# Half an expert's weights to a place of their own, weights by feature block, row 2 fed in parts, and three reorderings

## The edit

The gate-up weights are laid out by feature block first, with gate and up next to each other, and the down weights by output half first, so that a part of either is one run of memory per partition. One half (1 MB) of the gate-up weights of expert 4, the first of row 2, gets a place of its own (early_half, over mixer_gate's second half and residual_term), and is loaded ahead of row 0. The freed place in row 2's ring takes that half of expert 8 (row 4) in its stead. Expert 5's first half comes in two quarters, the first as soon as row 0 has used a quarter, and row 2's down weights come in two output halves. gate_difference moves into moe_gate's second half to make room; what used that as scratch moves to mixer_gate's second half. The first gather of a layer starts with the tiles whose table is written; in the pooling layer the mean squares of the norm before the experts and one scaling come earlier in VectorE's and ScalarE's order; and the first panel of an attention layer behind layer 0 waits for two gathers.

```diff
@@ -98,8 +98,8 @@
 def expert_layouts(inputs):
 
     both = np.stack([np.asarray(inputs["moe_w_" + n]) for n in ("gate", "up")], axis=2)
-    both = both.reshape(DEPTH, EXPERTS, 2, 2, KD // 2, 128, FE).transpose(3, 0, 1, 5, 2, 4, 6)
-    down = np.asarray(inputs["moe_w_down"]).reshape(DEPTH, EXPERTS, 2, 128, D).transpose(0, 1, 3, 2, 4)
+    both = both.reshape(DEPTH, EXPERTS, 2, 2, KD // 2, 128, FE).transpose(3, 0, 1, 5, 4, 2, 6)
+    down = np.asarray(inputs["moe_w_down"]).reshape(DEPTH, EXPERTS, 2, 128, 2, D // 2).transpose(0, 1, 3, 4, 2, 5)
     return {"gate_up_halves": np.ascontiguousarray(both).reshape(2, DEPTH, EXPERTS, 128, KD * FE),
             "down_rows": np.ascontiguousarray(down).reshape(DEPTH, EXPERTS, 128, 2 * D)}
 
...
@@ -135,9 +135,9 @@
     x = keep("x", [TILES, D])
     ring_at = top[0]
     panel = [keep(f"panel{i}", [KD, 512]) for i in range(4)]
-    gu_ring = [place(f"gate_up_weights{i}", [2, 2, KD // 2, FE], at=ring_at + i * size([KD, 512]))[0] for i in range(4)]
+    gu_ring = [place(f"gate_up_weights{i}", [2, KD // 2, 2, FE], at=ring_at + i * size([KD, 512]))[0] for i in range(4)]
     dn_at = top[0]
-    dn_ring = [keep(f"down_weights{i}", [2, D]) for i in range(4)]
+    dn_ring = [keep(f"down_weights{i}", [2, 2, D // 2]) for i in range(4)]
     dn2_at = dn_at + 2 * size([2, D])
     ada_ring = panel[2:4] + [place("ada_panel_third", [KD, 512], at=dn_at)[0]]
     gate_at = top[0]
...
@@ -228,13 +228,15 @@
     (hlo, hhi), _ = region(("h_lo", [TILES, D], R), ("h_hi", [TILES, D], R), start=mix0)
     (silu, act, actT), small_end = region(("silu", [FE]), ("act", [FE]), ("actT", [2, SLOTS]), start=small_at)
     assert small_end <= small_at + size([3 * FE])
-    (gdiff, grow), _ = region(("gate_difference", [D]), ("gate_of_slot", [D]), start=gate_at)
+    (grow, early_half), early_end = region(("gate_of_slot", [D]), ("early_half", [KD // 2, 2, FE]), start=gate_at)
+    assert early_end <= tmp_at + size([2, 512])
+    gdiff = moe_gate[:, 1, :]
     uprod = lpart[:, 0:UNITS * EXPERTS].rearrange("p (u e) -> p u e", e=EXPERTS)
 
     (ring,), hg_end = region(("hT_gathered", [RING, 2, 2 * SLOTS]))
     assert hg_end <= base + size([TILES, D])
     blocks = ring[:].rearrange("p (b s) c n -> p b (s c n)", b=3)
-    hgt, hg_alone, more_table = ybuf[:, 1, :], moe_gate[:, 1, :].rearrange("p (k s) -> p k s", k=KD), moe_gate[:, 1, 0:T]
+    hgt, hg_alone, more_table = ybuf[:, 1, :], gate_bc[:, 1, :].rearrange("p (k s) -> p k s", k=KD), gate_bc[:, 1, 0:T]
     (ofin,), _ = region(("y_final", [TILES, D]), start=mix0)
     y_rows = nc.dram_tensor("y_by_slot", (EXPERTS * CAP + 128, D), F, kind="Internal").ap()
     gate_rows = nc.dram_tensor("gate_rows", (2, 2, D), F, kind="Internal").ap()
...
@@ -431,13 +433,36 @@
 
     rows_of = lambda l, q: PAIRS // 2 * l + q // 2
 
-    def load_half(sp, l, e, slot, half, landed):
-
-        sp.dma_start(gu_ring[slot][:, half], at_e(gu_w[half], l, e).rearrange("p (a k f) -> p a k f", a=2, f=FE))\
-            .then_inc(sem(landed), 16)
+    def load_half(sp, l, e, slot, half, landed, by=16):
+
+        sp.dma_start(gu_ring[slot][:, half], at_e(gu_w[half], l, e).rearrange("p (k a f) -> p k a f", a=2, f=FE))\
+            .then_inc(sem(landed), by)
+
+    def load_early_half(sp, l):
+
+        sp.wait_ge(sem("mix_added"), 5 * (l + 1))
+        sp.wait_ge(sem("last_added"), l + 1)
+        sp.dma_start(early_half[:], gu_w[0][l, 4].rearrange("p (k a f) -> p k a f", a=2, f=FE)).then_inc(sem("early_landed"), 16)
+
+    def load_second_row(sp, l, before):
+
+        ks = KD // 4
+        w = gu_w[0][l, 5].rearrange("p (k a f) -> p k a f", a=2, f=FE)
+        for part, (free, n, landed, by) in enumerate((("row_quarter", l + 1, "quarter_landed", 16), ("row_gateup_half", before, "gu00_landed", 32))):
+            sp.wait_ge(sem(free), n)
+            sp.dma_start(gu_ring[GU_OF[0][1]][:, 0, ks * part:ks * part + ks], w[:, ks * part:ks * part + ks]).then_inc(sem(landed), by)
+        load_half(sp, l, 8, GU_OF[0][0], 0, "fourth_landed")
+        sp.wait_ge(sem("row_gateup"), before)
+        for s in range(2):
+            load_half(sp, l, 4 + s, GU_OF[0][s], 1, "gu01_landed")
+        for half in range(2):
+            sp.wait_ge(sem("row_down"), 2 * before - 1 + half)
+            for s in range(2):
+                sp.dma_start(dn_ring[DN_OF[0][s]][:, half], dn_w[l, 4 + s].rearrange("p (h c n) -> p h c n", h=2, c=2)[:, half])\
+                    .then_inc(sem("dn0_landed" if half else "down_half_landed"), 16)
 
     def load_down(sp, l, e, slot, landed):
-        sp.dma_start(dn_ring[slot][:], at_e(dn_w, l, e).rearrange("p (c n) -> p c n", n=D)).then_inc(sem(landed), 16)
+        sp.dma_start(dn_ring[slot][:], at_e(dn_w, l, e).rearrange("p (h c n) -> p h c n", h=2, c=2)).then_inc(sem(landed), 16)
 
     def load_row(sp, l, q, e0, e1, ready=(None, None)):
 
...
@@ -458,11 +483,11 @@
         for half in range(2):
             sp.wait_ge(sem(("row_gateup_half", "row_gateup")[half]), before)
             for i, e in enumerate(experts):
-                sp.dma_start(gu_ring[GU_OF[0][i]][:, half], at_e(gu_w[half], l, e).rearrange("p (a k f) -> p a k f", a=2, f=FE))\
+                sp.dma_start(gu_ring[GU_OF[0][i]][:, half], at_e(gu_w[half], l, e).rearrange("p (k a f) -> p k a f", a=2, f=FE))\
                     .then_inc(sem(f"rest_gu{half}_landed"), 32 // n)
         sp.wait_ge(sem("row_down"), 2 * before)
         for i, e in enumerate(experts):
-            sp.dma_start(dn_ring[DN_OF[0][i]][:], at_e(dn_w, l, e).rearrange("p (c n) -> p c n", n=D))\
+            sp.dma_start(dn_ring[DN_OF[0][i]][:], at_e(dn_w, l, e).rearrange("p (h c n) -> p h c n", h=2, c=2))\
                 .then_inc(sem("rest_dn_landed"), 32 // n)
 
     @block.sync
...
@@ -539,6 +564,8 @@
                 sp.wait_ge(sem("row_gateup_half"), ROWS * l)
                 atleast(sp, "o_gateup", sum(passes))
                 sp.wait_ge(*released(f - 2))
+                if l % 3 == 0:
+                    sp.wait_ge(sem("y_gathered1"), 16 * l)
                 load_first_half(sp, f, l, 0)
                 sp.wait_ge(sem("row_gateup"), ROWS * l)
                 sp.wait_ge(sem("y_gathered1"), 16 * l)
...
@@ -594,10 +621,17 @@
             load_row(sp, l, 1, 2, 3, tuple(released(last[s]) if s in last else (sem("ada_product"), STATIC_ADA)
                                            for s in range(2)))
             load_row_down(sp, l, 1, 2, 3)
+            load_early_half(sp, l)
             for q in range(2, PAIRS):
                 before = ROWS * l + q - 1
+                if q == 2:
+                    load_second_row(sp, l, before)
+                    continue
                 for half in range(2):
                     sp.wait_ge(sem(("row_gateup_half", "row_gateup")[half]), before)
+                    if q == 4 and half == 0:
+                        load_half(sp, l, 2 * q + 1, GU_OF[0][1], half, "gu00_landed", 32)
+                        continue
                     for s in range(2):
                         load_half(sp, l, 2 * q + s, GU_OF[q % 2][s], half, f"gu{q % 2}{half}_landed")
                 sp.wait_ge(sem("row_down"), 2 * before)
...
@@ -1262,6 +1296,24 @@
             last = PE.transpose(ps[half][:, k * 128:(k + 1) * 128], hgt[:, at:at + 128], ident)
         return last
 
+    def pe_first_piece(pe, l):
+
+        pe.wait_ge(sem("h_hi"), 2 * TILES * (l + 1))
+        if l:
+            pe.wait_ge(sem("row_hg_act"), half_count(l, 0, 0) - 1)
+        for n, part in enumerate((hhi, hlo)):
+            for t in range(TILES):
+                if n:
+                    pe.wait_ge(sem("h_lo"), 2 * TILES * l + t + 1)
+                elif t < TILES - 1:
+                    pe.wait_ge(sem("first_P"), (TILES - 1) * l + t + 1)
+                else:
+                    pe.wait_ge(sem("row_P"), P_count(l, 0))
+                for kk in range(2):
+                    last = PE.matmul(ps[0][:, 2 * SLOTS * kk:2 * SLOTS * (kk + 1)], part[:, t, kk * 128:(kk + 1) * 128], Pm[:, t, :],
+                                     start=t + n + kk == 0, stop=t * n * kk == TILES - 1)
+        last.then_inc(sem("row_gather"), 1)
+
     def pe_piece(pe, l, g, c):
 
         if c == 0:
...
@@ -1289,12 +1341,13 @@
         g, r = (DUOS, 0) if q == PAIRS else divmod(q, 2)
         return piece_place(g, k // 2)[:, k % 2, r * SLOTS:(r + 1) * SLOTS]
 
-    def pe_gateup(pe, hT_of, k, tiles):
+    def pe_gateup(pe, hT_of, k, tiles, early=False):
 
         width = 128 // len(tiles)
         for s, w in enumerate(tiles):
             last = PE.matmul(ps[2][width * s:width * s + width, :], hT_of(k)[:, width * s:width * s + width],
-                             gu_ring[w][:, 2 * k // KD, :, k % (KD // 2), :], start=k == 0, stop=k == KD - 1)
+                             early_half[:, k] if early and s == 0 and k < KD // 2 else gu_ring[w][:, 2 * k // KD, k % (KD // 2)],
+                             start=k == 0, stop=k == KD - 1)
```

(43 more changed lines are left out.)

## The computation

```python
def _moe(h, w_rg, b_rg, w_re, b_re, w_gate, w_up, w_down):
    ...
    pg = jax.nn.softmax((t @ w_rg + b_rg).astype(jnp.float32), axis=-1)
    p_top, g_idx = lax.top_k(pg, 1)
    ...
    pe_top, e_idx = lax.top_k(pe, TOP_K_IN_GROUP)
    w = p_top * pe_top / jnp.sum(pe_top, axis=-1, keepdims=True)
    ...
    hg = jnp.einsum('td,edf->tef', t, w_gate)
    hu = jnp.einsum('td,edf->tef', t, w_up)
    act = jax.nn.silu(hg) * hu * gates[:, :, None].astype(t.dtype)
    y = jnp.einsum('tef,efd->td', act, w_down)
```

```python
for i in range(DEPTH):          # reference(), shortened
    ...
    hp = _modulate(_rmsnorm(xp, norm1[i]), mp[0], mp[1])
    yp = mixer(hp)              # _attn_*, _pool_mixer or _retention_mixer; the same for xs
    xp = xp + mp[2] * yp
    hp = _modulate(_rmsnorm(xp, norm2[i]), mp[3], mp[4])
    xp = xp + mp[5] * _moe(hp, *moe_args)
```

## Where the time went without the edit

| what | value |
| --- | --- |
| time, median of 3 | 1464.27 us (1463.71 to 1472.55) |
| profiled execution: its own time, its span | 1466.04 us, 1464.2 us |
| TensorE matmul busy | 1378.8 us (94%), x6817 |
| VectorE, ScalarE busy | 745.6 us (51%), 306.2 us (21%) |
| mean granted TensorE clock | 0.990 |
| DMA, weight queue (q1) | 374.92 MB, 65.7% of 16 engines |
| gate-up matmuls (L1296) | 256.5 us x1280, 8.3 us idle before them, for their weights |
| down matmuls (L1310) | 131.5 us x640 |

### Profiler output for the unedited kernel

One profiled execution on the slowest core, in us unless ns is written; L12 is line 12 of the kernel. 1 busy time (PEld: TensorE's weight loads), 2 busy tenths in 40 slices (PEclk: granted clock), 3 DMA queues, 4 the chain that ended last, 5 costly groups with the idle time before them and its releaser, 6 DMA issues. The chain is left out here.

```text
span 1464.2 us, 18323 instructions
## 1 busy us (share of the span) xinstructions
PE 1378.8 (94%) x6817; PEld 740.2 (51%) x6817; DVE 745.6 (51%) x1860; ACT 306.2 (21%) x697; POOL 93.0 (6%) x102
## 2 busy tenths in 40 slices
PE   5998999999989998999999999999998899999995
PEld 2335545544455443556666666446443346464442
DVE  1154363654536544766667666216543657146444
ACT  2104404110142001611111111013100306141111
POOL 0000011000120001000000000100001110110003
PEclk9999999999999999999999999999999999999998
DMA  9988986899698997845555655247999941037995
GB/s 377 406 337 334 421 322 253 335 424 421 262 393 325 424 423 265 285 148 171 165 163 177 186 174 185 106 182 300 408 422 417 352 159 65 19 154 320 423 423 199
DMA packets 122245, 414.56 MB, mean 283 GB/s; under 512 B 7248, under 2 KB 63408, under 8 KB 86576
## 3 DMA queue, kind: packets, MB, share of 16 engines
q1 hardware_dynamic: 106784, 374.92, 65.7%
q10 hardware_dynamic: 11920, 25.94, 4.6%
q0 software_dynamic: 3456, 12.58, 2.4%
HBM read 391.89 MB, written 21.53 MB: 282 GB/s over the span
## 5 line engine op out<-in xcount | busy, mean ns | idle before, releaser
L1296 PE MATMUL bank<-gate_up_weights,hT_gathered 128*64 128x512 f32 (+1 forms) x1280 | 256.5, 599 | 8.3 <-DMA gate_up_weights<-in_gate_up_halves 8.3
L1296 PEld LDWEIGHTS bank<-gate_up_weights,hT_gathered 128*64 128x64 f32 (+1 forms) x1280 | 81.6, 132 | 175.2 <-issue 166.2
L1098 PE MATMUL bank<-panel,hT 128*128 128x512 f32 x384 | 166.3, 592 | 0.6 <-DVE hT L1527 0.6
L1310 PE MATMUL bank<-down_weights,actT 128*64 128x512 f32 (+1 forms) x640 | 131.5, 598 | 2.1 <-ACT actT L2669 1.9
L1819 DVE SCALAR_TENSOR_TENSOR ada_sums<-panel,cond_columns,ada_sums 128x384 f32<-128x384 f32 x224 | 121.1, 610 | 0.0
L1098 PEld LDWEIGHTS bank<-panel,hT 128*128 128x128 f32 x384 | 72.8, 190 | 88.7 <-issue 87.9
L2663 ACT ACTIVATE silu<-bank 128x256 f32<-128x256 f32 x36 | 13.9, 386 | 397.1 <-PE bank L1296 397.1
L1283 PE MATMUL bank<-P,h_hi 128*128 128x256 f32 (+1 forms) x480 | 89.0, 295 | 2.1 <-DVE P L2102 2.1
L751 PE MATMUL bank<-panel,oT 128*128 128x512 f32 x192 | 84.3, 595 | 1.3 <-ACT oT L2510 0.7
L1283 PE MATMUL bank<-P,h_lo 128*128 128x256 f32 (+1 forms) x480 | 83.7, 284 | 0.0
L1283 PEld LDWEIGHTS bank<-P,h_hi 128*128 128x128 f32 x480 | 68.5, 193 | 29.7 <-issue 22.7
(11 more groups left out here) (407 smaller groups left out, 1835.1 us busy)
## 6 DMA issues: line engine op xcount, KB each, us to landing
gate_up_weights<-in_gate_up_halves SPq DMA_DIRECT2D x134, 1024.0 KB, 14.4
down_weights<-in_down_rows SPq DMA_DIRECT2D x67, 1024.0 KB, 15.2
panel<-in_ada_panels SPq DMA_DIRECT2D x54, 1024.0 KB
panel<-in_w_ada SPq DMA_DIRECT2D x16, 1536.0 KB
ada_panel_third<-in_ada_panels SPq DMA_DIRECT2D x18, 1024.0 KB
y_by_slot<-y_rows ACTq DMA_DIRECT2D x32, 512.0 KB, 8.0
panel<-in_ret_w_in SPq DMA_DIRECT2D x15, 1024.0 KB
panel<-in_attn_w_qkv SPq DMA_DIRECT2D x4, 2048.0 KB
```

Of the source, the lines that this page charges most:

```text
L1098: last = PE.matmul(ps[t][:], hT[:, k, t * 128:(t + 1) * 128], panel[f % 2][:, k, :], start=k == 0, stop=k == KD - 1)
L1296: last = PE.matmul(ps[2][width * s:width * s + width, :], hT_of(k)[:, width * s:width * s + width], gu_ring[w][:, 2 * k // KD, :, k % (KD ...
L1310: last = PE.matmul(ps[6 + half][width * s:width * s + width, :], actT[:, c, width * s:width * s + width], dn_ring[w][:, c, half * 512:half ...
```

## On the chip

The kernel now needs 0.83% less time.

| what | before | after |
| --- | --- | --- |
| time, median of 11 runs each, taken together | 1468.73 us (1463.65 to 1475.10) | 1456.28 us (1454.19 to 1460.37) |
| ratio after to before, 95% interval | | 0.9917 (0.9901 to 0.9933) |
| profiled execution: its own time, its span | | 1454.33 us, 1452.5 us |
| TensorE matmul busy | | 1377.5 us (95%), x6817 |
| gate-up matmuls, idle before them for weights | | 1.1 us, for 8.3 us |

By the ratio the kernel got 0.83% faster, 12.2 us of 1468.73 (9.8 to 14.5 by its interval); between the two profiled spans it is 11.7 us. TensorE does the same 6817 matmuls in the same busy time within 1.3 us, so over the whole span nearly all of what left is idle time.

The account below looks back on a forecast made before the run. The prediction took TensorE (94% busy) to bound the kernel, with DMA as close in the expert rows; 7 + 2 + 1.5, about 10 us off, gave 1454 us, 8 in 10 between 1448 and 1462.

Parts of the forecast that it names:

- The mechanism: Expert rows: 1 MB per layer loaded before them and row 2's transfer started earlier cover TensorE's waits for full DMA engines.
- Loads: Expert rows, four layers: 7 us off the 8.3 us that TensorE waits as it catches up with the DMA engines.
- The head start: Expert rows: 1 MB loaded early (2.5 us) and a transfer begun a quarter product earlier (1.7 us), about 4 us per layer.
- First gather: Start of each layer's gather: four hi matmuls move under the table writes, about 0.5 us per layer, 2 us in all.
- Pooling layer: Pooling layer: mean squares and ScalarE's scaling brought forward take 1.5 us off 4.5 us of waits for x_scaled_mid.
- the last tile's chain: Pooling layer: it remains after the reordering, so only 1.5 us of the 4.5 us of waits was taken.
- The way to slower: Layer 3's first panel waits for two gathers, split loads share one in-order queue: some 10 us a time, 1480 us.

## Looking back

### Why the prediction was right, and where it was not

**The main cause.** The expert rows had been short of weights at the end of each layer, and half an expert's weights (1 MB per layer) in a place of its own, loaded before row 0, closed most of the gap. The four stretches of rows (one per layer, from row 0's first gate-up to the transposition of the rest row) shrank from 119.38, 120.08, 124.77 and 118.96 us to 117.92, 117.93, 119.26 and 117.92: 10.2 of the 11.7 us between the two profiles. With that half alone put back to its old place, 6.6 us of it were lost again (118.55, 119.30, 122.96 and 118.78 us), and the kernel took 1459.95 us (ratio 0.9928, 0.9908 to 0.9947), in four runs at a slightly higher granted clock (0.988 to 0.992, for 0.985 to 0.991). With the loads changed and none of the reorderings, the stretches kept all of the gain, and the kernel was 0.66% faster than before (ratio 0.9934, 0.9915 to 0.9954). Of the 3.6 us that stayed away when the half was put back, 1.7 us are one fall of TensorE's clock (below); no run takes the other 1.9 us apart into the earlier quarter, the split loads and the layout.

**The result against the forecast.** Forecast were 1454 us, 10 us less than the 1464.27 us of three runs, between 1448 and 1462. Measured were 1456.28 us and a ratio of 0.9917 (0.9901 to 0.9933), 12.2 us less than the kernel before, whose median over eleven runs is 1468.73 us. The start was 4.5 us too low and the gain 2 us too small, and these errors offset each other; that the forecast came within 2.3 us of the measured time is in part luck. The mechanism held. Of the terms, the rows gave 10.2 us for 7, the first gathers 2.3 for 2 and the pooling layer 0.55 for 1.5; the stretches that the sum did not have gave 1.3 us the other way.

**Loads, 7 us forecast, 10.2 us found.** The term was priced by the 8.3 us that TensorE waited for gate-up weights, of which 7 us were to go. That step held: these waits fell by 7.2 us, to 1.1, and TensorE's idle time in the four stretches by 7.3. The term put at nothing what the matmuls take longer behind such waits, and their busy time in the stretches fell by 2.9 us. 1.70 us of that stand in layer 2, in the rest row (the ninth, for tokens that found no slot). Behind a wait of 2.10 us there the granted clock fell to 0.50 (the lower level, 1.2 of 2.4 GHz), and 32 matmuls took 5.34 us instead of 3.64. The other 1.2 us are some 0.2 us for each of the five waits that went. In the kernel before, the stretches from 1126 us:

```profile
1126.00:1127.80 1.80, 0.00 (x0) 0.02 (x1) 0.00 (x0) 0.00 (x0) 0.00 (x0) 1.00 1.04 435
1127.80:1129.00 1.20, 1.19 (x8) 0.43 (x12) 0.00 (x0) 0.00 (x0) 0.00 (x0) 0.67 1.02 427
1129.00:1130.00 1.00, 1.00 (x9) 0.32 (x5) 0.00 (x0) 0.00 (x0) 0.00 (x0) 0.50 0.95 399
```

The 32 matmuls, with the wait ahead of them in brackets, before and after:

```profile
1127.81 5.34 PE L1296 MATMUL bank<-gate_up_weights,hT_gathered 128*32 128x512 f32 x32 [2.10 <-DMA gate_up_weights<-in_gate_up_halves]
```

```profile
1120.64 3.64 PE L1348 MATMUL bank<-gate_up_weights,hT_gathered 128*32 128x512 f32 x32 [1.15 <-DMA gate_up_weights<-in_gate_up_halves]
```

TensorE stood still with the DMA engines full (the first row holds 1.80 us of the 2.10), went on at full clock, and the clock fell within the next 1.20 us (0.67 on average). The Trainium skill, on the page "TensorE: Matmul & The Clock Gate" (section "HAM oscillation — how this bites in real kernels"), describes a wait for a transfer that leaves the products behind it at the lower clock. This trace agrees in the main, with 1.70 us for one such fall, though the first products still ran at the higher one. The wait alone does not decide it: with the half put back, TensorE waited 2.45 us at the same place, and the clock stayed up.

**The head start, "about 4 us per layer".** The sum took 2.5 us for the megabyte and 1.7 us for a transfer begun a quarter of a product earlier. That quarter is 0.5 MB, 1.2 us at 421 GB/s. With the quarter taken away and the early half kept, layers 0, 1 and 3 stayed at 117.92 us and only layer 2 grew, by 0.42 us. So the quarter adds little here beside the early half. Nor are bytes the whole matter: with that megabyte not loaded at all, and no place added, layers 0 and 1 won only 0.63 and 0.80 us, for 1.46 and 2.15 with the full change. The place counts: it lets the queue work while both ring places are full. In layer 1 the DMA share in the first 9 us of row 0 rose from 0.48 to 0.81. No run fills the added place late, so the place and its early load are not told apart.

**First gather, 2 us forecast as 0.5 us per layer.** In layers 1 to 3 the way from the first rank matmul (the first that ranks a layer's tokens) to row 0 shrank by 0.25, 0.23 and 0.04 us only (8.77 to 8.52, 8.73 to 8.50, 8.88 to 8.84). The wait did go, from 2.1 to 0.3 us, but the first piece of the gather then took longer: in layer 1 it was 1.78 us from its first matmul to the next piece's, where it had been 1.54. That the tables, which come one by one, pace it is likely and not shown. In layer 0 the way shrank by 1.74 us, 10.22 to 8.48, and most of that is the clock; so that all four layers together gave 2.3 us, close to the 2 forecast, is luck. In the kernel before:

```profile
254.74:257.53 2.79, 2.25 (x15) 1.80 (x15) 2.50 (x7) 0.91 (x1) 0.00 (x0) 1.00 1.02 423
257.53:258.20 0.67, 0.67 (x4) 0.67 (x5) 0.67 (x2) 0.00 (x0) 0.00 (x0) 0.72 0.97 403
258.20:260.60 2.40, 2.40 (x13) 2.40 (x13) 1.91 (x5) 0.33 (x1) 0.00 (x0) 0.50 1.03 430
```

In the changed kernel the clock held:

```profile
254.73:256.94 2.21, 2.21 (x15) 1.83 (x15) 1.92 (x5) 0.90 (x1) 0.00 (x0) 1.00 1.01 423
256.94:261.00 4.06, 4.06 (x32) 3.84 (x32) 3.64 (x9) 0.60 (x1) 0.00 (x0) 1.00 1.02 426
```

That the reordering holds it is not shown: with the reorderings alone the clock fell at this very place all the same (9.67 us).

**Pooling layer, 1.5 us forecast, 0.55 us found** (61.08 to 60.53 us from the end of layer 0's rows to layer 1's first rank matmul). The term was priced by 4.5 us of waits for x_scaled_mid, of which only 3.1 stood in this layer; the longest of them went from 2.86 to 2.27 us. The forecast held that the last tile's chain sets a limit; no run takes that chain apart. Three other kernels with the new order took 59.61 to 60.85 us for this way, two without it 61.05 and 61.20. The first gather and this order were worth 0.3% (1466.95 us, ratio 0.9970, 0.9951 to 0.9990) when they were made alone.

**The way to slower did not come about.** It was that layer 3's first panel, held back for two gathers, and the split loads in one queue would each cost TensorE some 10 us. The panel was waited for, 2.2 us; yet the way from the end of layer 2's rows to layer 3's first rank matmul was 176.50 us for 177.44 before. Row 2 never waited: it began 13.73 us behind row 1 in every kernel. Whether the wait for the gathers itself helps was not tried alone; with the half expert put back and that wait kept, TensorE did not wait for the panel, and the way took 174.17 us.

**What went the other way.** Between layers 1 and 2 the changed kernel's profile is 3.0 us longer. First the kernel before, then the changed one:

```profile
574.27:1000.65 426.38, 418.17 (x1606) 251.22 (x1607) 250.40 (x590) 89.56 (x178) 20.08 (x22) 1.00 0.56 187
```

```profile
568.11:997.53 429.42, 419.88 (x1606) 253.07 (x1606) 250.85 (x590) 89.50 (x178) 19.52 (x22) 1.00 0.56 186
```

The same 1606 matmuls were busy 1.7 us longer, as much as a fall of the clock took there (0.72 on average from 618 to 624 us, 0.28 of 6 us). TensorE was also idle 1.3 us longer, 1.2 of it in waits for y_rows, the rows' outputs, at the start of the next layer. The five other kernels took 430 to 432 us for this way, two of them without the changed loads, and TensorE was busy for 421.3 to 422.8 us of it; so the profile of before was the short one, and the 3.0 us are not put down to the change. That is argued from these stretches; no run isolates it.

### What to carry to other kernels

Price a stream of equal rows by the length of its whole stretch against the floor that undisturbed rows set (here 117.92 us), and not by the listed waits alone: these forecast the idle time well (7.2 of 8.3 us went), and left out 2.9 us that the matmuls took longer, 1.70 of it by one fall of the clock. Where transfers are full at the end of a stretch and stand still at its start, look for memory that is free just then, for one more place to load into; a place added and filled ahead counted for more here than fewer bytes or an earlier release. A wait removed on paper gives only what the work behind it doesn't take back: in layer 1 the gather began 0.6 us sooner and ended 0.25 us sooner.

### What the runs showed of the hardware

The places at which the clock falls differ between the profiles of these kernels, also where their programs are the same. In layer 2's rest row the granted clock fell to 0.50 behind a wait of 2.10 us in the kernel before, and behind one of 2.08 us in the kernel with the reorderings alone. With the early half put back, TensorE waited 2.45 us at the same place and went on at full clock:

```profile
1128.07 3.64 PE L1344 MATMUL bank<-gate_up_weights,hT_gathered 128*32 128x512 f32 x32 [2.45 <-DMA gate_up_weights<-in_gate_up_halves]
```

```profile
1128.07:1132.70 4.63, 4.18 (x36) 1.37 (x36) 0.42 (x1) 0.38 (x1) 2.60 (x3) 1.00 0.73 266
```

Early in the retention layer the changed kernel had a fall, 0.72 on average from 618 to 624 us, and the kernel before had 1.00 there. Over eleven runs the changed kernel's mean granted clock lay between 0.985 and 0.991 and its time between 1454.19 and 1460.37 us, the three fastest runs at 0.991 and the slowest at 0.986. The length of a wait alone does not tell whether the clock falls. The Trainium skill, on the page "TensorE: Matmul & The Clock Gate" (section "What's actually happening"), has the clock at two levels, and says that how many products run at the lower one at a kernel's start varies between runs of one kernel. These traces agree on the levels: 1.00 and 0.50 are the only steady values in them. Of the second, the runs here show only that the mean clock of one program varies.

The weight stream ran at 421 to 425 GB/s from HBM in layer 2 for 60 us and more. The page "DMA: Bandwidth & Descriptors" of the Trainium skill (section "Where 436 GB/s comes from") puts 435 GB/s to the ports of SBUF and lets HBM bind a core's reads at about 358; the measured rate is close to the first and well over the second, so in these runs of one core alone the second does not hold.
